# Second mixer of a two-block float32 model: state products turned over, and the output projection summed in three scaled parts

**Profiler page.** One profiled execution on the slowest core, in us unless ns is written; L12 is line 12 of the kernel. 1 busy time (PEld: TensorE's weight loads), 2 busy tenths in 40 slices (PEclk: granted clock), 3 DMA queues, 4 the chain that ended last, 5 costly groups with the idle time before them and its releaser, 6 DMA issues.

```text
span 1420.2 us, 20878 instructions
## 1 busy us (share of the span) xinstructions
PE 1411.3 (99%) x8226; PEld 1200.3 (85%) x8226; DVE 992.4 (70%) x1366; ACT 835.3 (59%) x1337; POOL 80.7 (6%) x86
## 2 busy tenths in 40 slices
PE   9999999999999999999999999999999999999998
PEld 8887888888888878888888888888888888888886
DVE  5698766676567987666666788676666788666665
ACT  7775555444467654555555788454545788555553
POOL 0113200000002220000000000000000000000001
PEclk9999999999999999999999999999999999999999
DMA  8754456666375445466664525567663634556661
GB/s 286 223 154 122 158 163 197 198 197 195 110 226 178 149 135 164 153 206 208 191 189 141 177 90 164 178 193 220 191 184 108 221 105 141 177 187 196 195 189 57
DMA packets 174513, 245.51 MB, mean 173 GB/s; under 512 B 18881, under 2 KB 117841, under 8 KB 174417
## 3 DMA queue, kind: packets, MB, share of 16 engines
q1 hardware_dynamic: 174224, 244.11, 54.8%
q10 hardware_dynamic: 192, 0.08, 0.0%
HBM read 243.10 MB, written 1.05 MB: 172 GB/s over the span
## 4 chain that ended last, share of the span: by engine, by line
PE 98%; DVE 1%; POOL 0%; ACT 0%; issue 0%; POOLq 0%
PE misc L931 21%; PE acc L570 19%; PE acc L576 19%; PE acc L573 19%; PE misc L935 11%; PE misc L664 3%; PE misc L706 1%; PE misc L672 1%; PE misc L731 1%; PE misc L883 1%; PE misc L884 1%; PE misc L881 0%; PE misc L685 0%; DVE w_lo L1470 0%; PE misc L785 0%; PE misc L581 0%
## 5 line engine op out<-in xcount | busy, mean ns | idle before, releaser
L1470 DVE TENSOR_TENSOR w_lo<-w_raw,w_hi 128x1024 fp32r<-128x1024 f32 (+2 forms) x466 | 551.1, 1205 | 219.7 <-ACT w_hi L1050 218.1
L1050 ACT ACTIVATE w_hi<-w_raw 128x1024 fp32r<-128x1024 f32 (+2 forms) x466 | 473.1, 1039 | 243.5 <-PE misc L935 171.5
L931 PE MATMUL misc<-h_both,w_hi 128*128 128x512 f32 x1280 | 319.7, 392 | 0.0
L931 PEld LDWEIGHTS misc<-h_both,w_hi 128*128 128x128 f32 x1280 | 232.7, 189 | 43.3
L570 PE MATMUL acc<-w_hi,h_both 128*128 128x512 f32 (+2 forms) x768 | 206.7, 390 | 0.5 <-ACT h_both L1089 0.5
L576 PE MATMUL acc<-w_hi,h_both 128*128 128x512 f32 (+2 forms) x768 | 198.8, 380 | 1.0 <-DVE h_both L1511 1.0
L573 PE MATMUL acc<-w_lo,h_both 128*128 128x512 f32 (+2 forms) x768 | 198.7, 380 | 0.0
L935 PEld LDWEIGHTS misc<-h_both,w_lo 128*128 128x128 f32 x1280 | 174.6, 190 | 12.5
L935 PE MATMUL misc<-h_both,w_lo 128*128 128x256 f32 x1280 | 178.5, 282 | 0.0
L576 PEld LDWEIGHTS acc<-w_hi,h_both 128*128 128x128 f32 x768 | 140.7, 188 | 28.8 <-DVE h_both L1511 2.1
L573 PEld LDWEIGHTS acc<-w_lo,h_both 128*128 128x128 f32 x768 | 140.8, 188 | 27.6 <-DVE w_lo L1470 0.2
(11 more groups left out here) (237 smaller groups left out, 1199.9 us busy)
## 6 DMA issues: line engine op xcount, KB each, us to landing
w_raw<-in_w_in SPq DMA_DIRECT2D x112, 512.0 KB, 4.6
w_raw<-in_w_gate SPq DMA_DIRECT2D x176, 256.0 KB, 3.1
w_raw<-in_w_up SPq DMA_DIRECT2D x176, 256.0 KB, 3.7
w_raw<-in_w_down SPq DMA_DIRECT2D x88, 512.0 KB, 4.1
w_raw<-in_w_out SPq DMA_DIRECT2D x40, 512.0 KB, 3.7
w_raw<-in_w_in SPq DMA_DIRECT2D x16, 336.0 KB, 4.5
w_raw<-in_w_proj_a SPq DMA_DIRECT2D x8, 512.0 KB, 4.1
w_raw<-in_w_proj_b SPq DMA_DIRECT2D x8, 512.0 KB, 3.9
```

Source lines behind the costliest of these rows:

```text
L931: pe.matmul(bank[:, :], w_hi[:, r, cols], h_both[:, tile, :, :].rearrange("p u t -> p (u t)"), start=tile == 0, stop=False)
L1050: act.activation(w_hi[:, g % RING, 0:w], w_raw[:, g % RING, 0:w], ACT.Copy)\
L1470: dve.tensor_tensor(w_lo[:, g % RING, 0:w], w_raw[:, g % RING, 0:w], w_hi[:, g % RING, 0:w].bitcast(F32), ALU.subtract)\
```

**Timings so far.**

| what | value |
|---|---|
| median of 3 runs | 1421.56 us |
| the profiled execution, its own time | 1422.04 us |
| its span in the profile | 1420.2 us |
| TensorE matmuls (PE) busy | 1411.3 us, 99% |
| VectorE (DVE) busy | 992.4 us, 70% |
| ScalarE (ACT) busy | 835.3 us, 59% |
| GpSimd (POOL) busy | 80.7 us, 6% |
| granted TensorE clock, mean | 0.999 |
| chain that ended last | PE 98%, DVE 1% |

**Task.**

```python
def ssd_chunked(xs, dt, a_neg, bm, cm):
    ...
    cb = jnp.einsum('bclgn,bcsgn->bcgls', cc, bc)
    m_mat = cb[:, :, :, None] * segsum_exp(a)
    y_diag = jnp.einsum('bcgels,bcsgep->bclgep', m_mat, xg)
    ...

def hybrid_mixer(h, w_in, conv_w, conv_b, dt_bias, a_log, d_skip, ssm_norm, w_out, cos, sin):
    ...
    y = ssd_chunked(xs, dt, a_neg, bm, cm) + d_skip.astype(jnp.float32)[:, None] * xs.astype(jnp.float32)
    y = y.reshape(bsz, s, SSM_INNER).astype(h.dtype) * jax.nn.silu(z)
    gsize = SSM_INNER // SSM_GROUPS
    y = rmsnorm(y.reshape(bsz, s, SSM_GROUPS, gsize), ssm_norm.reshape(SSM_GROUPS, gsize))
    y = y.reshape(bsz, s, SSM_INNER)
    return jnp.concatenate([attn, y], axis=-1) @ w_out
```

**Modification.** The job `Y` takes two head pairs. It loads 64 columns of `xs` as the stationary operand and moves the decays (256 columns for the first token tile's keys, 128 for the second's), the two heads of a pair on the two halves of the output's partitions, so that channels lie on partitions. The gate z is turned instead of the result (`zT`), and silu is made from a tanh. Squares are summed over channels by VectorE and a small matmul (`ms`). The gain is folded into the stationary operand, and the output projection is summed in three parts of two slots; VectorE adds each to `x`, the second and third with the inverse RMS of their group as scale. The decays have four buffers instead of three.

```diff
@@ -172,10 +171,10 @@
 
     order = """
         nT0 nT1 q nT2 nT3 q q q kd cvT0 cvT1 kd kd xb0 xb0 qkT0 qkT1 qkT2 qkT3 qkT4 xb0 S0 S1 xb0 xb1 xb1
-        PT0 PT1 S2 S3 xb1 O0 xT0 xT1 xb1 xb2 PT2 PT3 S4 S5 xb2 O2 xT2 xT3 xb2 xb2 PT4 PT5 z0 O4 pad0 xT4 xT5
+        PT0 PT1 S2 S3 xb1 O0 xT0 xT1 xb1 xb2 PT2 PT3 S4 S5 xb2 O2 xT2 xT3 xb2 xb2 PT4 PT5 z0 O4 pad0 pad1 pad2 xT4 xT5
         z0 cs z0 z0 xsT0 xsT2 xsT1 xsT3 cr0 cr1 z1 cb0 cb1
-        z1 y0 cr2 cr3 z1 y1 z1 y2 cr4 cr5 wo0 y3 wo0 y4 cr6 cr7 wo1 y5 wo1 ssT0 ssT1 y6 y7 wo0 wo0 wo1
-        ssT2 ssT3 wo1 wo0 wo0 wo1 mT0 mT1 wo1 mT2 mT3"""
+        z1 cr2 cr3 z1 Y0 z1 zT0 zT1 cr4 cr5 wo0 Y1 wo0 cr6 cr7 wo1 Y2 ms0 wo1 zT2 zT3 wo0 wo0 Y3 wo1 wo1
+        wo0 ms1 wo0 wo1 mT0 mT1 wo1 mT2 mT3"""
...
-    {**{("q", i): f"nT{i}" for i in range(4)}, ("wo0", 0): "O4", ("wo0", 2): "ssT1",
-     ("wo0", 4): "ssT3"},
+    {**{("q", i): f"nT{i}" for i in range(4)}, ("wo0", 0): "O4", ("wo0", 2): "ss3",
+     ("wo0", 4): "ss7"},
...
-        Ex = (carve(20292, 2, 384), carve(21060, 2, 384), carve(22852, 2, 384))
-        ys = carve(2048, NT, SI)
+        Ex = (carve(20292, 2, 384), carve(21060, 2, 384), carve(22852, 2, 384), carve(21828, 2, 384))
+        ysT = carve(2048, 8, T)
+        szT = carve(13344, 8, T)
+        sqs = carve(0, 8, T)
...
-                    sp.dma_start(gains[:, G_SSM:G_SSM + SI], row("ssm_norm_2", l, SI)).then_inc(par_in, 16)
...
+                part = 2 if c.stat == "mix" else len(c.slots)
+                if i and i % part == 0:
+                    pe.wait_ge(*DV_.at(layer, f"{name}.s{i // part - 1}"))
...
-                                      i == len(c.slots) - 1 and kk == nk - 1,
+                        cells.append((acc[2 * o.pair[name] + t][:, 0:c.ncols], st, tile, t, i % part == 0 and kk == 0,
+                                      i % part == part - 1 and kk == nk - 1,
...
-                elif kind == "y":
-                    pe.wait_ge(*DV_.at(layer, f"M{i}"))
-                    if i in (0, 4):
-                        pe.wait_ge(*AC.at(layer, f"xs{2 + i // 4}"))
+                elif kind == "Y":
+                    pe.wait_ge(*DV_.at(layer, f"M{2 * i + 1}"))
+                    if i in (0, 2):
+                        pe.wait_ge(*AC.at(layer, f"xs{2 + i // 2}"))
                     b = bank_of(layer, name)
-                    for u in range(2):
-                        hd = 2 * i + u
-                        E = Ex[PAIRS.index(i) % 3][:, u, :]
-                        cols = slice(hd * SP, (hd + 1) * SP)
-                        pe.matmul(b[:, u * SP:(u + 1) * SP], E[:, 0:P], xs[:, 0, cols], start=True, stop=True)
-                        at = P + u * SP
-                        pe.matmul(b[:, at:at + SP], E[:, P:2 * P], xs[:, 0, cols], start=True, stop=False)
-                        mm = pe.matmul(b[:, at:at + SP], E[:, 2 * P:3 * P], xs[:, 1, cols], start=False, stop=True)
+                    for half in range(2):
+                        hp = 2 * i + half
+                        for keys in range(NT):
+                            for u in range(2):
+                                cols = slice((2 * hp + u) * SP, (2 * hp + u + 1) * SP)
+                                mm = pe.matmul(b[64 * u:64 * u + 64, half * T + keys * P:(half + 1) * T], xs[:, keys, cols],
+                                               Ex[hp % 4][:, u, 2 * keys * P:(2 + keys) * P],
+                                               start=keys == 0, stop=keys == 1)
                     mm.then_inc(*PE.mark(name))
-                elif kind == "ssT":
-                    pe.wait_ge(*DV_.at(layer, f"ys{i // 2}"))
-                    transposes(layer, name, [ys[:, t, k * P:(k + 1) * P] for k in (2 * i, 2 * i + 1)
+                elif kind == "zT":
+                    pe.wait_ge(*AC.at(layer, f"z{i // 2}.t1"))
+                    transposes(layer, name, [zs[:, t, k * P:(k + 1) * P] for k in (2 * i, 2 * i + 1)
                                              for t in range(NT)])
+                elif kind == "ms":
+                    pe.wait_ge(*DV_.at(layer, f"sq{i}"))
+                    b = bank_of(layer, name)
+                    for t in range(NT):
+                        mm = pe.matmul(b[:, 2 * t:2 * t + 2], sqs[:, 4 * i, t * P:(t + 1) * P], halves[:, 0:2],
+                                       start=True, stop=True)
+                    mm.then_inc(*PE.mark(name))
...
-                def group_squares(g):
-
-                    act.wait_ge(*DV_.at(layer, f"ysz{g}"))
-                    for t in range(NT):
-                        c = M_HG + 2 * g + t
-                        act.activation(zs[:, t, 512 * g:512 * g + 512], ys[:, t, 512 * g:512 * g + 512], ACT.Square,
-                                       scale=(SI // 2) ** -0.5,
-                                       accum_out=small[:, c:c + 1]).then_inc(*AC.mark(f"ms.s{g}"))
+                def turned_gate(i):
+
+                    b = wait_bank(layer, f"zT{i}")
+                    act.activation(szT[:, 2 * i:2 * i + 2, :], b[:, :].rearrange("p (k t) -> p k t", k=2), ACT.Tanh,
+                                   scale=0.5).then_inc(*AC.mark(f"tanh{i}"))
+
+                def gated_rows(i):
+
+                    act.wait_ge(*DV_.at(layer, f"v{i}"))
+                    act.activation(sqs[:, 2 * i:2 * i + 2, :], ysT[:, 2 * i:2 * i + 2, :], ACT.Square,
+                                   scale=SI ** -0.5).then_inc(*AC.mark(f"sq{i}"))
+                    for k in (2 * i, 2 * i + 1):
+                        act.activation(h_hi[:, k, :], ysT[:, k, :], ACT.Copy, scale=conv[:, 60 + k:61 + k])\
+                            .then_inc(*AC.mark(f"hi.ss{k}"))
...
-                    act.activation(zs[:, t, 0:512], acc[2 * ORD[1].pair["z0"] + t][:, :], ACT.Silu,
+                    act.activation(zs[:, t, 0:512], acc[2 * ORD[1].pair["z0"] + t][:, :], ACT.Copy,
...
                 copy_product(layer, "z1", lambda t: zs[:, t, 512:1024], rms="x")
+                turned_gate(0)
+                turned_gate(1)
                 decays(4)
                 decays(5)
-                split_until(layer, ORD[1].before["misc", "cr6"] + LOOK)
-                group_squares(0)
+                gated_rows(0)
+                split_until(layer, ORD[1].before["misc", "Y1"] + LOOK)
+                gated_rows(1)
                 decays(6)
                 decays(7)
-                operand(layer, "ssT0")
-                operand(layer, "ssT1")
-                split_until(layer, ORD[1].before["misc", "y7"] + LOOK)
-                act.wait_ge(*AC.at(layer, "z1.t1"))
-                for t in range(NT):
-                    act.activation(zs[:, t, 512:1024], zs[:, t, 512:1024], ACT.Silu).then_inc(*AC.mark("z1_silu"))
-                group_squares(1)
-                operand(layer, "ssT2")
-                operand(layer, "ssT3")
+                turned_gate(2)
+                turned_gate(3)
+                gated_rows(2)
+                split_until(layer, ORD[1].before["misc", "Y3"] + LOOK)
+                gated_rows(3)
...
-                def head_pair_out(hp):
-
-                    dve.wait_ge(*PE.at(layer, f"y{hp}"))
-                    b = misc[ORD[1].turn[f"y{hp}"] % 4]
-                    for u in range(2):
-                        hd = 2 * hp + u
-                        cols = slice(hd * SP, (hd + 1) * SP)
-                        src = b[:, 0:T].rearrange("p (t c) -> p t c", t=NT)[:, :, u * SP:(u + 1) * SP]
-                        dve.scalar_tensor_tensor(out=ys[:, :, cols], in0=xs[:, :, cols],
-                                                 scalar=prm[:, 32 + hd:33 + hd], in1=src, op0=ALU.mult, op1=ALU.add)\
-                            .then_inc(*DV_.mark(f"y{hp}"))
+                def pairs_out(i):
+
+                    split_until(layer, ORD[1].before["misc", f"Y{i}"] + LOOK)
+                    dve.wait_ge(*PE.at(layer, f"Y{i}"))
+                    b = misc[ORD[1].turn[f"Y{i}"] % 4]
+                    for half in range(2):
+                        hp = 2 * i + half
+                        dve.scalar_tensor_tensor(out=ysT[:, hp, :], in0=cv[:, hp, :], scalar=dcol[:, hp:hp + 1],
+                                                 in1=b[:, half * T:(half + 1) * T], op0=ALU.mult, op1=ALU.add)\
+                            .then_inc(*DV_.mark(f"Y{i}"))
+
+                def turned_gate(i):
+
+                    split_until(layer, ORD[1].before["misc", f"zT{i}"] + LOOK)
+                    dve.wait_ge(*AC.at(layer, f"tanh{i}"))
+                    b = misc[ORD[1].turn[f"zT{i}"] % 4]
+                    v = szT[:, 2 * i:2 * i + 2, :].rearrange("p k t -> p (k t)")
+                    dve.scalar_tensor_tensor(out=v, in0=v, scalar=1.0, in1=b[:, :], op0=ALU.add, op1=ALU.mult)\
+                        .then_inc(*DV_.mark(f"zT{i}"))
+
+                def gated(i):
+
+                    dve.wait_ge(*DV_.now(layer))
+                    v, z = (u[:, 2 * i:2 * i + 2, :] for u in (ysT, szT))
```

(132 more changed lines are left out.)

**Outcome.** The edit cost 1.5% of the run time.

The changed kernel took 1442.85 us (median of 4 runs, 1442.30 to 1443.42) against 1421.62 us for the kernel before in the same session: ratio 1.0148, 95% interval 1.0135 to 1.0160. It is 21.2 us slower.

The account below looks back on a forecast made before the run. TensorE was taken to bound the kernel everywhere: 1421.6 - 22.3 + 3.1 = 1402.4 us for TensorE alone, 1410 us with VectorE taking part back. The likeliest was put between the two, 1407 us, range 1400.5 to 1415.

Parts of the forecast that it names:

- VectorE's added work: Stretch from 848 us: adds, gate products, outputs and sums, less outputs and scalings that go, make about 7 us more per layer.
- What bounds the kernel: TensorE bounds everywhere, busy all 60.00 us from 848 to 908 us; shortening its work shortens the end if VectorE keeps up.
- The saving on TensorE: State products, both layers: 36.8 us become 14.5 us, so 22.3 us go; the new sums take back 3.1 us.
- the old products: State products before the change, both layers: 192 records at 0.19 us each, 36.8 us.
- the sums over channels: The new small `ms` matmuls on TensorE: 16 more records of about 0.19 us, 3.1 us.
- The price of the new product: Turned state products, both layers: 128 records, half at 0.076 us and half at 0.15 us, 14.5 us together.
- The pace of 0.19 us a record: Old state products: each record moves only 64 columns, and the 128-column weight load sets the pace of 0.19 us.
- How much of it TensorE would feel: Stretch from 848 us: VectorE takes part of the saving back, so it shrinks by 6 rather than 10 us.
- four splits off into the feed-forward: Four of VectorE's 1.22 us splits can wait until the feed-forward, leaving about 53 us of its 57.7 us.
- the forecast's rule: VectorE in the stretch from 848 us needs only its remaining work, about 53 us, plus a little idle time.
- the way to the other side: VectorE's longer serial chain delays splits and accumulator restarts: some 12 us of TensorE waits per layer, 1426 us.
- all slower outcomes together: Whole kernel slower by over 0.2%: chance 0.06.

**Why the prediction was wrong.**

The prediction was 1407 us and faster; the kernel became 21.2 us slower, 1442.85 us.

**Main cause.** The change took about 7 us from TensorE and put 15.7 us more on VectorE, in a stretch of each layer (in the first 52.7 us, from 848 us to the feed-forward's first turn) where VectorE was already busy for 86% of the time, together with longer chains through VectorE and ScalarE that TensorE's small jobs wait for in a fixed order. TensorE stopped for 18.8 us, and ran at half clock behind the long stops, 9.0 us more: 18.8 + 9.0 - 7 is the loss, as an account of TensorE's time. With VectorE's added work taken away the kernel took 1434.1 us, with three waits moved and all work kept 1436.4 us, with both 1424.2 us. So VectorE's added work and the three waits together account for 18.7 of the 21.2 us, and neither does it alone.

**What bounds the kernel.** "What shortens TensorE's work shortens the end, as long as VectorE keeps up" was right, and the condition is where it broke.

**The saving on TensorE** was the first term that was mis-sized: 36.8 us for the old products, 14.5 us for the new, 19.2 us saved after the sums over channels. The 36.8 us were the added busy sums of three lines that alternate on TensorE. A record of theirs lasts 0.27 to 0.28 us and a new one starts every 0.11 us, so each line's sum contains the others' time. From the start of one job to the start of the next, a pair took 1.3 us before and 0.77 us after: 20.8 and 12.3 us, a net saving of about 7 us. The price of the new product (14.5 forecast) and of the sums (3.1 forecast, 1.4 measured) was off by little; the old product's was off by 16 us. The pace of 0.19 us a record fell with it: twelve records took 1.3 us, 0.11 us each. Whether the weight load sets that pace, as the forecast had it, no run shows.

**VectorE's added work** was forecast at 7 us a layer and measured at 7.85 us. This term was right.

**How much of it TensorE would feel** was the step that failed most. The forecast filled nearly all of VectorE's idle time and put four splits off into the feed-forward, so that the stretch would shrink by 6 us a layer. Neither happened. The splits done ahead of the feed-forward's first turn were 18 before and 18 after. VectorE's idle share of the stretch did not shrink, 14% before and 16% after: it is spent in waits for ScalarE, TensorE and GpSimd, 4.6 us of it for the rounded halves of splits (1.5 us before). The first layer's stretch grew by 9.9 us for 7.0 us more work. In the kernel before, 7.7 us a layer of idle VectorE work with no other change cost 5.5 us a layer; by the forecast's rule it should have cost next to nothing.

**The order.** The prediction named, as the way to the other side, a longer serial chain with 12 us of waits a layer and 1426 us. That is what came, with 9.4 us of waits and 4.5 us of half clock a layer. It put the clock at nothing, and took off a saving that was too large, so its time was too low by 17 us; and all slower outcomes together were given a chance of 0.06. The places can be read from the order lists: the fifth and sixth decay jobs are issued together and need the bank of the first product, whose reader stands behind splits on VectorE and began 6.7 us after the product was ready; the pads gave a turn of channels the bank that the attention's output had just filled, 1.6 us a layer.

**Moving a stop is not removing it.** With the first sum over channels moved three places back in TensorE's order its 7.5 us of stops fell to 0.7 us, and 7.2 us appeared six places further on in the order; the time stayed at 1443.0 us. My own first theory, that three badly placed jobs made the loss and that moving them would give 1415 us, fell with that: all three moved gave 1436.4 us.

The Trainium skill, "TensorEngine Tiling (Array Packing)", section "When to Use Tiling", recommends exactly this swap with column tiling for a moving side of 64 or fewer, and its section "PSUM Bottleneck" warns that the evacuation may then bound. This case agrees with the first: the product became shorter, 1.54 against 2.60 us for two pairs. It agrees with the second only in part. VectorE could not follow, but not because of the product's own results, which it now reads in 3.5 us a layer where it took 4.7 us before; what grew is the other work of the change, the added sums into `x` and the gate above all.

What stays open is the exact split between amount and order. They do not add: the moves gave 6.4 us with the full work and 9.9 us without the added work. And where the added work was taken away, the chains became shorter with it; only the run with 7.7 us a layer of unrelated work has the amount by itself. The last 9.6 us between 1424.2 us and the 1414.6 us that TensorE's own work would allow were not taken apart by a run. Their largest piece, 2.0 us a layer, is a product waiting for a bank whose reader waits for ScalarE's tanh, behind four splits; no run took work from ScalarE, so its share is not shown.

**What to carry to other kernels.**

Price a group of short matmuls by the distance between the starts of neighbouring jobs, never by adding busy sums of lines that alternate. Before work is moved from the bounding engine to one that is at 85% in the same stretch, do not count on its idle time: here each added us lengthened the stretch by 0.7 us when it was unrelated work, and by 1.4 us when it came with the longer chains. And when a wait is moved in a fixed order, look for the next job that hangs on the same chain before counting it as gained.

**What was not expected of the hardware.**

A stop of TensorE of 3.4 to 4.0 us was followed by 4 to 7 us in which the mean granted clock was 0.50 to 0.66 of full speed, 9.0 us of TensorE's time beside about 15 us of the stops themselves. Stops of 2.6 us in the kernel with the three moves were followed by 0.57 in the next 4 us of one layer and 0.64 in the other:

```profile
865.70:869.70 4.00, 4.00 (x20) 3.02 (x21) 4.00 (x7) 3.27 (x8) 0.00 (x0) 0.57 0.74 243
```

The length of a stop alone does not decide it. In the kernel with VectorE's added work gone and the jobs moved, both stops of 2.0 us were followed by a clock of 1.00. In the kernel before with 7.7 us of unrelated VectorE work a layer, one stop of 2.0 us was followed by 1.00 and the other by 0.52:

```profile
870.34:874.34 4.00, 4.00 (x26) 3.60 (x27) 3.97 (x7) 1.04 (x3) 0.00 (x0) 1.00 0.88 321
1201.01:1205.01 4.00, 4.00 (x18) 3.90 (x19) 3.97 (x7) 1.04 (x3) 0.00 (x0) 0.52 0.82 291
```

Nor did half clock always cost time. In that kernel the first layer had stops of 2.0, 1.4 and 1.0 us at full clock and grew by 5.2 us; the second had one stop of 2.0 us and 3.4 us of loss at half clock, and grew by 5.4 us. With the first product read earlier, a stop of 2.55 us was followed in one layer by a loss of 1.5 us to the clock and then a stop of 3.65 us, in the other by none and then a stop of 5.21 us: 7.7 and 7.8 us. While VectorE's chain sets the pace, a slower TensorE only arrives later at its next wait. So of the 9.0 us in the changed kernel, the 3.9 us behind the first long stop of each layer were probably no cost of their own, and the 5.1 us behind the last one, where no further stop follows in the stretch, were; this division is read from the traces and was not tested by a run.

The busy row hides all of this: TensorE was busy for 2.2 us more after a change that gave it 7 us less to do.
